# A hybrid decoder layer on eight cores: sixteen raw weight buffers, low parts on one engine, a shorter wait for decay factors, and masked copies over the identity

## The chip, the cores and the metric

One Trainium2 chip, eight cores, one launch. Every core runs the same program on its own inputs: core c gets the rows of x up to and including its own block of 128 tokens, padded in front to 1024, and returns those 128 rows of the output. No core talks to another. The metric is the device time of the slowest core in microseconds (us), the median of several executions.

The engines are named as in the profile: PE is TensorE's matmuls (PEld its weight loads), DVE is VectorE, ACT is ScalarE, POOL is GpSimd, SP is the engine that issues all DMAs here.

## The reference, cut to what matters

```python
def rwkv7_recurrence(r, w, k, v, a, b):
    def step(S, inp):
        rt, wt, kt, vt, at, bt = inp
        sa = jnp.einsum('bhij,bhj->bhi', S, at)
        S = S * wt[:, :, None, :] + sa[..., None] * bt[:, :, None, :] + vt[..., None] * kt[:, :, None, :]
        return S, jnp.einsum('bhij,bhj->bhi', S, rt)
...
def reference(x, ...):
    h = rms_norm(x, attn_norm_g[l])
    z = h @ w_in[l]
    attn_out = sliding_window_attention(q, k, v, attn_sinks[l])
    rwkv_out = rwkv7_time_mix(...)
    x = x + jnp.concatenate([attn_out, rwkv_out], axis=-1) @ w_out[l]
    h = rms_norm(x, mlp_norm_g[l])
    x = x + jnp.square(jax.nn.relu(h @ w_up[l])) @ w_down[l]
    return rms_norm(x, final_norm_g)
```

Everything is float32: 1024 tokens, model width 1024, 8 attention heads and 8 RWKV heads of 64, inner width 4096.

## The kernel before

**Products in two parts.** A float32 operand of a large product is split into a high part (a copy rounded to the matmul's own format, made by ACT) and a low part (operand minus high part). A product is then three passes: high by high, high by low, low by high. For each raw weight block that a DMA brings, ACT writes `wu_hi` or `w_hi`, and DVE or POOL subtracts to get `wu_lo` or `w_lo`.

**Stage 1, the input projection.** 20 units of 128 columns of w_in (`N_IN`), the first 9 for all 1024 tokens (`N_ALL`), the others for the core's last 256. Unit q comes into raw buffer q % 9 (`RAW`). DVE scales what PE leaves in the banks and makes the token shift (`shift`); POOL makes the low part of each unit (`split_unit`), with DVE taking half of it from unit 9 on.

**Stage 2, the recurrence.** 8 tiles of 128 tokens, each of two chunks of 64. Per tile: decay sums `cs`, `dm`; scaled keys `bt` and `kt` (`bt` by POOL in `abk`, after `pc` in `exps` and the product `aa` in `dpe`); `lab` = products of `bt` and `at` under a strict mask; then the inverse of a unit triangular 64 by 64 matrix, for 4 head pairs in each of two groups g, doubled over 6 levels with steps `y1`, `z1`, ... `y5`, `z5` (`LT`, `X`, `XT`, `IY`, `IYL`, `TT`); and the state updates `as`, `u`, `bu` of the tile before, chunk by chunk. In `li` the unit diagonal is added to `LT` and the product with the mask `level[0]` gives the first `XT`: DVE does group 0 and POOL group 1 (lines 1138 and 861).

**Stage 3, output projection and MLP.** 72 pieces of 128 by 1024 weights: 8 `out`, then 32 `up` and 32 `down` in groups of 8. Piece m uses raw buffer (20 + m) % 9, and `w_hi`, `w_lo` buffer m % 4 (`RING`). ACT and the subtracting engine work 3 pieces (`LEAD`) ahead of PE. `on_pool(m)` gives each third piece's `w_lo` to POOL, the others to DVE. Pieces 0 to 6 (`EARLY`) are split while the last tile is still in work.

**What sets the order.** The order is written out by hand: the lists `FIRST`, `BETWEEN`, `ITERATION`, `ITERATION_LAST` and `TAIL` give (step, tile) pairs, and each engine runs its own part of each step in that order, held back only by semaphores. After the last list, each engine loops over the pieces. SP issues its DMAs in order too: the load of piece m waits until the low part of what stood in its buffer has been made (`wait_low`, line 424), which is piece m - 9. Between the ninth and the tenth piece SP waits for the last tile and loads `x2`, the rows for the residual.

**The lines that the text speaks of** (before): `exps` 879 with `need("state", 2 * (t - 1))`, that is, both chunks of tile t - 2 done; `shifted` on POOL 854; `lab` 1122; `split_piece` 664 (ACT), 934 (POOL), 1268 (DVE); `added` 1296 (residual sum); `squared` 1315; `yg` 1260; `var` 930 (POOL's power -0.5). All of DVE's `TT_` calls in these steps show as L1056, POOL's as L839, ACT's as L495. PE's passes of a piece are L1698, L1701 (the one that reads `w_lo`) and L1704; transposes are L1362.

## Time and profile before

| what | value |
|---|---|
| median of 3 runs | 522.7 us (521.81 to 524.56) |
| the profiled execution, time | 522.28 us |
| its span, slowest core | 520.6 us (cores 516.6 to 520.6) |
| busy PE / DVE / POOL / ACT | 90% / 69% / 46% / 43% of the span |
| DMA | 56.01 MB, mean 108 GB/s |

The span is the time from the first to the last instruction on the slowest core; the time of the execution lies 1.68 us above it. Busy shares are over stages that have different limits, so the rows by stage further down matter more than this table. In a row of a timeline, the bracket tells how long the engine sat idle before it and whose instruction ended that.

### The profile page before, as it was taken

The numbers are of one execution on the slowest core, as the hardware profiler recorded it, in microseconds if no ns is written. First come the engines' busy times: TensorE is split into PE (matmuls) and PEld (weight loads), VectorE is DVE, ScalarE is ACT, GpSimd is POOL, SyncE is SP. The second block draws the span as 40 slices with busy tenths as digits, with TensorE's granted clock in tenths as the row PEclk, the third lists the DMA queues.
The fourth block names the chain that finished last, engine by engine and source line by source line (L and its number), as shares of the span: only waits on it lengthen the run. The fifth ranks groups of instructions, "written<-read, shape, count | busy, mean of one in ns | idle before, by whom it ended". The sixth has DMA issues, their size and how long they took to land.

```text
span 520.6 us, 14461 instructions; the slowest of 8 cores (516.6 to 520.6 us)
## 1 busy us (share of the span) xinstructions
PE 468.6 (90%) x6096; PEld 403.1 (77%) x6096; DVE 360.7 (69%) x559; ACT 226.2 (43%) x401; POOL 240.2 (46%) x220
## 2 busy tenths in 40 slices
PE   3999999999998899999999999899996888889884
PEld 2777888888987788889898988688784677678753
DVE  2937344655976879677787877574547699988993
ACT  2770000102251435444445545237424578577752
POOL 4868842323574443554545353620113346456542
PEclk9999999999998999999999999899978799999998
DMA  8994141111631000000000000101205589999951
GB/s 230 250 251 160 42 121 42 41 42 40 196 129 42 3 4 3 4 3 4 4 3 5 3 4 4 42 4 42 89 34 166 172 274 323 327 328 302 342 192 40
DMA packets 16047, 56.01 MB, mean 108 GB/s; under 512 B 2160, under 2 KB 2160, under 8 KB 15984
## 3 DMA queue, kind: packets, MB, share of 16 engines
q1 hardware_dynamic: 15984, 55.09, 33.9%
q8 instruction: 49, 0.80, 0.7%
q14 instruction: 14, 0.11, 0.1%
HBM read 54.56 MB, written 0.52 MB: 106 GB/s over the span
## 4 chain that ended last, share of the span: by engine, by line
PE 61%; DVE 19%; issue 7%; POOL 6%; ACT 4%; DMA 2%; SPq 0%; POOLq 0%; DVEq 0%; ACTq 0%
PE bank L1390 18%; PE bank L1439 15%; DVE w_lo L1056 8%; PE bank L1395 4%; PE bank L1701 4%; PE bank L1704 3%; PE bank L1362 3%; PE bank L1698 3%; PE bank L1645 3%; DMA w_raw<-in_x 2%; POOL bt L839 2%; POOL aa L839 2%; DVE state L1183 2%; ACT w_hi L495 2%; PE bank L1658 1%
## 5 line engine op out<-in xcount | busy, mean ns | idle before, releaser
L1056 DVE TENSOR_TENSOR w_lo<-w_raw,w_hi 128x1024 fp32r<-128x1024 f32 x48 | 88.4, 1881 | 15.1 <-ACT w_hi L495 15.1
L839 POOL TENSOR_TENSOR w_lo<-w_raw,w_hi 128x1024 fp32r<-128x1024 f32 x24 | 63.0, 2626 | 67.6 <-ACT w_hi L495 67.6
L495 ACT ACTIVATE w_hi<-w_raw 128x1024 fp32r<-128x1024 f32 x72 | 75.3, 1059 | 26.9 <-PE bank L1704 24.8
L763 POOL TENSOR_TENSOR wu_lo<-w_raw,wu_hi 128x512 fp32r<-128x512 f32 (+1 forms) x20 | 44.4, 2222 | 56.7 <-ACT wu_hi L495 56.5
L495 ACT ACTIVATE wu_hi<-w_raw 128x1024 fp32r<-128x1024 f32 x20 | 21.0, 1056 | 92.7 <-PE bank L1390 68.7
L1390 PE MATMUL bank<-h_hi,wu_hi 128*128 128x512 f32 x144 | 47.5, 393 | 0.5 <-DVE h_lo L975 0.5
L1439 PE MATMUL bank<-X,LT 64*64 64x64 f32 (+1 forms) x1280 | 47.4, 220 | 0.6 <-DVE zkv L1018 0.5
L1390 PE MATMUL bank<-h_lo,wu_hi 128*128 128x512 f32 x144 | 47.0, 389 | 0.0
L1390 PE MATMUL bank<-h_hi,wu_lo 128*128 128x512 f32 x144 | 46.9, 389 | 0.0
L495 ACT ACTIVATE X<-bank 128x256 f32<-128x256 f32 x64 | 24.5, 384 | 51.7 <-PE bank L1439 49.1
L1439 PEld LDWEIGHTS bank<-X,LT 64*64 64x64 f32 x1280 | 42.1, 134 | 3.9 <-issue 0.8
L1439 PE MATMUL bank<-IY,XT 64*64 64x64 f32 x1024 | 38.3, 220 | 3.5 <-DVE IY L1056 3.5
L1014 DVE TENSOR_TENSOR z_tmp<-bank,rs1b 128x512 f32<-128x512 f32 x18 | 11.7, 688 | 40.4 <-PE bank L1390 40.4
L1439 PEld LDWEIGHTS bank<-IY,XT 64*64 64x64 f32 x1024 | 33.9, 134 | 5.7 <-DVE IY L1056 5.6
L1390 PEld LDWEIGHTS bank<-h_hi,wu_hi 128*128 128x128 f32 x144 | 27.0, 188 | 6.6 <-issue 1.1
L1390 PEld LDWEIGHTS bank<-h_lo,wu_hi 128*128 128x128 f32 x144 | 27.0, 188 | 5.8 <-issue 0.2
L1390 PEld LDWEIGHTS bank<-h_hi,wu_lo 128*128 128x128 f32 x144 | 27.0, 188 | 5.6
L1056 DVE TENSOR_TENSOR IY<-bank,level 128x256 f32<-128x256 f32 x64 | 24.7, 411 | 4.5 <-PE bank L1439 4.1
L1395 PE MATMUL bank<-h_hi,wu_hi 128*128 128x256 f32 x88 | 25.9, 294 | 1.1 <-DVE z_tmp L1018 1.1
L1172 DVE STREAM_TRANSPOSE XT<-X 128x256 f32<-128x256 f32 x48 | 19.1, 424 | 9.0 <-ACT X L495 8.8
L1395 PE MATMUL bank<-h_lo,wu_hi 128*128 128x256 f32 x88 | 25.3, 287 | 0.0
L1701 PE MATMUL bank<-w_lo,u_hi 128*128 128x512 f32 x64 | 20.4, 400 | 5.3 <-DVE w_lo L1056 5.3
(233 smaller groups left out, 1103.5 us busy)
## 6 DMA issues: line engine op xcount, KB each, us to landing
w_raw<-in_w_rest SPq DMA_DIRECT2D x72, 512.0 KB, 7.2
w_raw<-in_w_units SPq DMA_DIRECT2D x20, 512.0 KB, 5.6
w_raw<-in_x SPq DMA_DIRECT2D x8, 512.0 KB, 12.3
x<-in_x_own SPq DMA_DIRECT2D x1, 512.0 KB, 3.9
gf_s<-in_g_final SPq DMA_DIRECT2D x1, 512.0 KB, 9.4
out<-y_out SPq DMA_DIRECT2D x2, 256.0 KB, 2.4
w2a_s<-in_w2a SPq DMA_DIRECT2D x1, 256.0 KB, 13.5
g_s<-in_g SPq DMA_DIRECT2D x1, 256.0 KB, 15.3
```

What stands on the lines that cost most here:

```text
L495: return nc.scalar.activation(o, i, f, **kw)
L763: G.tensor_tensor(flat(wu_lo[n % UNIT_RING][:])[:, c], w_raw[n % RAW][:, c], flat(wu_hi[n % UNIT_RING][:])[:, c].bitcast(F32), ALU.subtrac ...
L839: return G.tensor_tensor(o, a, b, op)
L1056: return V.tensor_tensor(o, a, b, op)
L1172: V.transpose(flat(to[:]), flat(X[g][:])).then_inc(done["XT"], 1)
L1362: return nc.tensor.transpose(to, src, ident[:])
L1390: o = M(ps[2 * (n % 2) + h][:], w[u_][:, k, :], a[:, 2 * h:2 * h + 2, k, :], start=first, stop=last)
L1395: o = M(ps[4 + n % 2][:, 0:2 * P], w[u_][:, k, :], a[:, TILES // 2 - 1, k, :], start=first, stop=last)
L1439: return M(to, w, m, start=True, stop=True)
L1645: o = M(ps[U_BANK][rows(ch), c], TT[t % 2][g][rows(ch), a, :], R_s[rows(ch), h, :], start=True, stop=True, skip_group_check=True)
L1698: M(ps[banks + h][:], hi[:, k, :], wh[:, h * HALF:(h + 1) * HALF], start=first, stop=False)
L1701: M(ps[banks + h][:], hi[:, k, :], wl[:, h * HALF:(h + 1) * HALF], start=False, stop=False)
```

## The change

Seven things change:

1. **Raw buffers.** Seven buffers are added for the pieces of stage 3, in memory that is free by then (three once the first 9 units are done, four once all 20 are). Pieces go round 16 slots in the order `SLOTS`; a load waits for the low part of piece m - 16.
2. **Low parts.** `on_pool` is gone: DVE makes `w_lo` of all 72 pieces, POOL of none.
3. **Decay factors.** In `exps` POOL's `pc` waits for `state` 2t - 3 (one chunk of tile t - 2) in place of 2t - 2.
4. **Masked copies.** `LT` and a new first factor `XT0` hold the identity, written once by POOL in `shifted` (4 copies of 128x256). In each tile DVE copies the bank over `LT` where `strict` is set, and over `XT0` where `level[0]` is set. The products and sums of `li` on DVE and POOL are gone, and step `z1` reads `XT0`.
5. Banks `lab0`, `lab1` are free once `XT0` has been copied; `level[0]` no longer has the identity in it.
6. POOL's power for the second norm stands after the loop over the pieces, which had its low parts in it.
7. Several semaphores are merged into one that counts on (`rs_norm`, `x2_norm`, `fin_norm`, `vr`, `den`), with the same waits.

```diff
-def on_pool(m):
-    return m % 3 == 2
+EXTRA = 7
+SLOTS = [2, 3, 4, 5, 6, 7, 8, 9, 10, 11, 0, 1, 12, 13, 14, 15]
+def slot_of(q):
+    return q % RAW if q < N_IN else SLOTS[(q - N_IN) % len(SLOTS)]
...
             def load_w(q):
-                if q >= RAW:
+                s = slot_of(q)
+                if q >= N_IN + len(SLOTS):
+                    wait_low(sp, q - len(SLOTS))
+                elif s >= RAW:
+                    sp.wait_ge(proj_full, units_done(N_ALL if s < RAW + 3 else N_IN, 2))
+                elif q >= N_IN:
+                    wait_low(sp, s + RAW * ((N_IN - 1 - s) // RAW))
+                elif q >= RAW:
                     wait_low(sp, q - RAW)
...
-            for q in range(1, N_IN + RAW):
+            for q in range(1, N_IN + len(SLOTS)):
                 load_w(q)
...
             def shifted(_):
                 pool.wait_ge(z_ok, N_SHIFT)
+                pool.wait_ge(proj_full, units_done(N_ALL, 2))
+                for g in range(2):
+                    for to in (LT[g], XT0[g]):
+                        G.tensor_copy(to[:], across(ident_c[:], PAIRS)).then_inc(done["unit_diag"], 1)
...
-            def li(t):
-                need("LT", 2 * t + 2)
-                TT_(LT[1][:], LT[1][:], across(ident_c[:], PAIRS), ALU.add).then_inc(done["LI1"], 1)
...
-                TT_(XT[1][:], LT[1][:], across(level[0][:], PAIRS)).then_inc(done["XT1_1"], 1)
...
-                need("state", 2 * (t - 1))
+                need("state", 2 * t - 3)
...
             def split_piece(m):
-                if not on_pool(m):
-                    dve.wait_ge(w_hi_ok, m + 1)
+                dve.wait_ge(w_hi_ok, m + 1)
...
             def lab(t):
-                    TT_(LT[g][:], squares(bank(f"lab{g}")), across(strict[:], PAIRS)).then_inc(done["LT"], 1)
+                    need("unit_diag", 2 * g + 2)
+                    V.copy_predicated(LT[g][:], across(strict[:].bitcast(I32), PAIRS), squares(bank(f"lab{g}")))\
+                        .then_inc(done["LT"], 1)
+                    if t:
+                        wait_full(dve, f"z{g}_1", t - 1)
+                    V.copy_predicated(XT0[g][:], across(level[0][:].bitcast(I32), PAIRS), squares(bank(f"lab{g}")))\
+                        .then_inc(done[f"XT1_{g}"], 1)
...
             def li(t):
-                need("LT", 2 * t + 1)
-                TT_(LT[0][:], LT[0][:], across(ident_c[:], PAIRS), ALU.add).then_inc(done["LI0"], 1)
...
-                TT_(XT[0][:], LT[0][:], across(level[0][:], PAIRS)).then_inc(done["XT1_0"], 1)
                 for g in range(2):
                     need(f"XT1_{g}", t + 1)
-                    V.transpose(flat(X[g][:]), flat(XT[g][:])).then_inc(done["X0"], 1)
+                    V.transpose(flat(X[g][:]), flat(XT0[g][:])).then_inc(done["X0"], 1)
```

**The order of instructions.** At the start of stage 2 on POOL, between the low parts of units 16 and 17 (names with numbers are buffers). Before:

```order
L763 TENSOR_TENSOR wu_lo_166<-w_raw_56,wu_hi_164 128x512
L839 TENSOR_TENSOR kk<-zT,vecs 128x512
L763 TENSOR_TENSOR wu_lo_169<-w_raw_57,wu_hi_168 128x512
L839 TENSOR_TENSOR rn_90<-rn_90,neg_half 128x8
L873 TENSOR_SCALAR aa<-aa 128x512
```

Now:

```order
L890 COPY LT_114<-ident_c 128x256
L890 COPY XT_0_125<-ident_c 128x256
L890 COPY LT_115<-ident_c 128x256
L890 COPY XT_1_126<-ident_c 128x256
L870 TENSOR_TENSOR kk<-zT,vecs 128x512
L793 TENSOR_TENSOR wu_lo_171<-w_raw_57,wu_hi_170 128x512
L870 TENSOR_TENSOR rn_90<-rn_90,neg_half 128x8
L900 TENSOR_SCALAR aa<-aa 128x512
```

Four copies stand ahead of the first `kk`.

On DVE in stage 2, steps `lab`, `lak` and `li` of the second tile. Before:

```order
L1056 TENSOR_TENSOR LT_114<-bank,strict 128x256
L1056 TENSOR_TENSOR LT_115<-bank,strict 128x256
L1056 TENSOR_TENSOR LakT_133<-bank,strict 128x256
L1056 TENSOR_TENSOR LakT_134<-bank,strict 128x256
L1056 TENSOR_TENSOR LT_114<-LT_114,ident_c 128x256
L1056 TENSOR_TENSOR XT_120<-LT_114,level_69 128x256
L1148 STREAM_TRANSPOSE X_118<-XT_120 128x256
L1148 STREAM_TRANSPOSE X_119<-XT_121 128x256
```

Now:

```order
L1140 COPY_PREDICATED LT_114<-strict,bank 128x256
L1144 COPY_PREDICATED XT_0_125<-level_69,bank 128x256
L1140 COPY_PREDICATED LT_115<-strict,bank 128x256
L1144 COPY_PREDICATED XT_1_126<-level_69,bank 128x256
L1068 TENSOR_TENSOR LakT_135<-bank,strict 128x256
L1068 TENSOR_TENSOR LakT_136<-bank,strict 128x256
L1159 STREAM_TRANSPOSE X_118<-XT_0_125 128x256
L1159 STREAM_TRANSPOSE X_119<-XT_1_126 128x256
```

Eight rows as before, but the two that waited for `LT` are gone, and POOL's two with them (`LT_115` and `XT_121`).

On DVE at the end of the last tile, from the group norm (`yc`) to the residual sum (`x`). Before:

```order
L1056 TENSOR_TENSOR yc<-yc,lnw_s 128x512
L1056 TENSOR_TENSOR w_lo_174<-w_raw_55,w_hi_170 128x1024
L1056 TENSOR_TENSOR yc<-yc,rstd_98 128x512
L1056 TENSOR_TENSOR yc<-yc,bv 128x512
L1056 TENSOR_TENSOR m_lo<-bank,m_hi 128x512
L1056 TENSOR_TENSOR w_lo_176<-w_raw_57,w_hi_172 128x1024
L1056 TENSOR_TENSOR w_lo_177<-w_raw_49,w_hi_173 128x1024
L1056 TENSOR_TENSOR w_lo_175<-w_raw_51,w_hi_171 128x1024
L1056 TENSOR_TENSOR w_lo_176<-w_raw_52,w_hi_172 128x1024
L1056 TENSOR_TENSOR x_178<-x_178,bank 128x512 x2
```

Now:

```order
L1068 TENSOR_TENSOR yc<-yc,lnw_s 128x512
L1068 TENSOR_TENSOR w_lo_183<-w_raw_55,w_hi_179 128x1024
L1068 TENSOR_TENSOR w_lo_184<-w_raw_56,w_hi_180 128x1024
L1068 TENSOR_TENSOR yc<-yc,rstd_98 128x512
L1068 TENSOR_TENSOR yc<-yc,bv 128x512
L1068 TENSOR_TENSOR m_lo<-bank,m_hi 128x512
L1068 TENSOR_TENSOR w_lo_185<-w_raw_57,w_hi_181 128x1024
L1068 TENSOR_TENSOR w_lo_186<-w_raw_172,w_hi_182 128x1024
L1068 TENSOR_TENSOR w_lo_183<-w_raw_173,w_hi_179 128x1024
L1068 TENSOR_TENSOR w_lo_184<-w_raw_174,w_hi_180 128x1024
L1068 TENSOR_TENSOR w_lo_185<-w_raw_49,w_hi_181 128x1024
L1068 TENSOR_TENSOR x_187<-x_187,bank 128x512 x2
```

Pieces 5 and 8, which POOL had, stand in DVE's row now: one ahead of `yc<-yc,rstd`, one ahead of the sum.

## Rows read from the trace of the kernel before

**Rows 1.** Windows: length, busy PE, PEld, DVE, ACT, POOL; granted clock, DMA share, GB/s
```profile
186.00:329.00 143.00, 135.31 (x3534) 124.79 (x3532) 109.91 (x270) 67.38 (x170) 64.72 (x71) 1.00 0.02 4
...
407.00:513.00 106.00, 96.26 (x416) 76.12 (x416) 89.97 (x56) 74.02 (x81) 56.43 (x22) 0.98 0.82 269
```

**Rows 2.** Who waited for whom: us in total, times, longest us
```profile
PE bank L1701 <- DVE w_lo L1056: 9.5, 7, 1.4
...
PE bank L1362 <- POOL bt L839: 6.3, 7, 2.4
```

**Rows 3.** Writers of w_lo: duration min/median/max, ns
```profile
L1056 DVE TENSOR_TENSOR w_lo<-w_raw,w_hi x48: 1208/1224/3433, 359.4 to 507.5; 128x1024 fp32r<-128x1024 f32 x48
L839 POOL TENSOR_TENSOR w_lo<-w_raw,w_hi x24: 2352/2476/3264, 371.5 to 508.9; 128x1024 fp32r<-128x1024 f32 x24
```

**Rows 4.** Timeline of DVE, POOL and PE in the MLP
```profile
423.99 3.40 DVE L1056 TENSOR_TENSOR w_lo<-w_raw,w_hi 128x1024 fp32r<-128x1024 f32 x1
...
423.85 2.47 POOL L839 TENSOR_TENSOR w_lo<-w_raw,w_hi 128x1024 fp32r<-128x1024 f32 x1 [1.99 <-ACT w_hi L495]
...
427.45 0.73 PE L1701 MATMUL bank<-w_lo,h_hi 128*128 128x512 f32 x2 [1.42 <-DVE w_lo L1056]
```

**Rows 5.** A window of the MLP; its piece loads from 430: count, KB, us to landing
```profile
475.00:485.00 10.00, 9.41 (x41) 7.18 (x39) 9.21 (x4) 7.67 (x8) 7.40 (x3) 1.00 1.00 327
...
w_raw<-in_w_rest SPq DMA_DIRECT2D x41, 512.0 KB, 8.0
```

**Rows 6.** Timeline, end of the last tile to the residual sum
```profile
390.23 2.35 POOL L839 TENSOR_TENSOR w_lo<-w_raw,w_hi 128x1024 fp32r<-128x1024 f32 x1
...
388.34 1.06 ACT L495 ACTIVATE w_hi<-w_raw 128x1024 fp32r<-128x1024 f32 x1 [0.20 <-PE bank L1704]
...
390.36 2.77 DVE L1056 TENSOR_TENSOR yc<-yc,rstd 128x512 f32<-128x512 f32 x1 [0.47 <-POOL rstd L839]
...
401.05 1.06 ACT L495 ACTIVATE w_hi<-w_raw 128x1024 fp32r<-128x1024 f32 x1 [0.31 <-PE bank L1704]
...
403.96 1.27 DVE L1056 TENSOR_TENSOR x<-x,bank 128x512 f32<-128x512 f32 x2
```

**Rows 7.** Timeline of POOL, start of stage 2; POOL's earlier copies
```profile
L779 POOL COPY IYL<-ident_c x2: 396/396/397, 4.9 to 5.3; 128x256 f32<-128x256 f32 x2
...
141.82 1.49 POOL L839 TENSOR_TENSOR kk<-zT,vecs 128x512 f32<-128x512 f32 x1
...
146.31 1.81 POOL L763 TENSOR_TENSOR wu_lo<-w_raw,wu_hi 128x512 fp32r<-128x512 f32 x1 [3.00 <-ACT wu_hi L495]
```

**Rows 8.** Timeline of a steady tile: DVE, POOL, PE
```profile
205.63 0.68 DVE L1056 TENSOR_TENSOR kt<-k,e 128x512 f32<-128x512 f32 x1
...
205.89 1.09 POOL L839 TENSOR_TENSOR pc<-pe,pm 128x4 f32<-128x4 f32 x2 [3.86 <-DVE state L1183]
...
207.83 1.12 PE L1439 MATMUL bank<-TT,IYL 64*64 64x32 f32 x32 [0.36 <-DVE IYL L1160]
209.60 0.66 PE L1362 MATMUL bank<-ident,bt 128*128 128x128 f32 x4 [0.65 <-POOL bt L839]
```

**Rows 9.** The same steps for the second tile, whose pc has no wait for a state
```profile
182.01 1.75 DVE L1119 SCALAR_TENSOR_TENSOR at<-kk,xw 128x512 f32<-128x512 f32 x1
...
181.62 1.59 POOL L839 TENSOR_TENSOR bt<-aa,e 128x512 f32<-128x512 f32 x1
...
184.67 1.12 PE L1439 MATMUL bank<-TT,IYL 64*64 64x32 f32 x32 [0.65 <-DVE IYL L1160]
185.72 0.66 PE L1362 MATMUL bank<-ident,bt 128*128 128x128 f32 x4
```

**Rows 10.** DVE's lab and li of a steady tile, and PE's y1
```profile
258.69 0.76 DVE L1056 TENSOR_TENSOR LT<-bank,strict 128x256 f32<-128x256 f32 x2 [2.96 <-PE bank L1439]
...
261.44 0.77 DVE L1148 STREAM_TRANSPOSE X<-XT 128x256 f32<-128x256 f32 x2
...
262.65 0.27 PE L1439 MATMUL bank<-X,LT 64*64 64x64 f32 x1
```

More of the change, by code:

```diff
@@ L160, with loads_before @@
 EARLY = 7
+SLOTS = [2, 3, 4, 5, 6, 7, 8, 9, 10, 11, 0, 1, 12, 13, 14, 15]
+def slot_of(q):
+    return q % RAW if q < N_IN else SLOTS[(q - N_IN) % len(SLOTS)]
+def loads_before(q):
+    s = slot_of(q)
+    units = sum(u % RAW == s for u in range(min(q, N_IN)))
+    return (1 <= s <= TILES) + units + max(q - N_IN, 0) // len(SLOTS)
 TURN = 3
-def on_pool(m):
-    return m % 3 == 2
 def units_done(n, parts):
@@ L256, in build @@
         at = [at0, r("at1", block)]
-        r.at += 4 * HALF
+        XT0 = [r(f"XT0_{i}", square) for i in range(2)]
         B_tok = [r(f"B_tok{i}", toks) for i in range(2)]
@@ L301, in build, with at_byte @@
                  for ap in (rs1b[:], z_tmp[1][:, 1:]) for j in range(2)]
+        def at_byte(name, offset):
+            return nc.alloc_sbuf_tensor_at(name, [P, D], F32, offset=offset)
+        w_raw += [at_byte(f"w_raw{RAW + i}", LATE_AT + 4 * KB4 + KB4 * i) for i in range(2)]
+        w_raw.append(at_byte(f"w_raw{RAW + 2}", LATE_AT + 13 * KB4))
+        w_raw.append(at_byte(f"w_raw{RAW + 3}", LATE_AT + 17 * KB4))
+        w_raw.append(at_byte(f"w_raw{RAW + 4}", LATE_AT + 19 * KB4))
+        w_raw += [at_byte(f"w_raw{RAW + 5 + i}", STAGE_2_END + KB4 * i) for i in range(2)]
         xs = w_raw[1:1 + TILES]
@@ L424, in wait_low @@
         def wait_low(eng, q):
-            m = q - N_IN
-            if m < 0 or on_pool(m):
-                eng.wait_ge(low_pool, min(q + 1, N_IN) + sum(on_pool(j) for j in range(m + 1)))
-                if N_ALL <= q < N_IN:
+            if q < N_IN:
+                eng.wait_ge(low_pool, q + 1)
+                if q >= N_ALL:
                     eng.wait_ge(low_half_v, q - N_ALL + 1)
             else:
-                eng.wait_ge(low_v, sum(not on_pool(j) for j in range(m + 1)))
+                eng.wait_ge(low_v, q - N_IN + 1)
         def wait_raw(eng, q):
-            eng.wait_ge(raw_in[q % RAW], 16 * (q // RAW + (2 if q % RAW else 1)))
+            eng.wait_ge(raw_in[slot_of(q)], 16 * (loads_before(q) + 1))
         def run(steps):
@@ L479, in _ @@
             sp.dma_start(x2[:], x_own_in).then_inc(x_own_in_ok, 16)
-            for q in range(N_IN + RAW, N_IN + PIECES):
+            for q in range(N_IN + len(SLOTS), N_IN + PIECES):
                 load_w(q)
@@ L1261, in yg @@
                 need("yn3", 1)
-                need("rstd", 1)
+                need("vr", VAR_ROOT)
                 TT_(yh, yh, spread(rstd8[:], HEAD)).then_inc(done["yn4"], 1)
@@ L1590, in level_z @@
                         if k < LEVELS - 1:
-                            eight(f"z{g}_{k}", t, lambda to, a, c: product(to, XT[g][c, a, :], IY[g][c, a, :]))
+                            eight(f"z{g}_{k}", t, lambda to, a, c: product(to, (XT if k > 1 else XT0)[g][c, a, :], IY[g][c, a, :]))
                         else:
```

118 lines of the change are left out of this document (53 added, 65 removed).

## The prediction

> **What bounds the kernel now.** I read the windows by stage first. PE is busy 135.31 of 143.00 us in the steady part of the recurrence and 96.26 of 106.00 us in the MLP [rows 1]. So PE is the bound of both, and a gain is worth only what it takes out of PE's idle time. The list of waits says who ends that idle time: in the MLP `w_lo` from DVE, 7 times, 9.5 us together, no wait over 1.4 us; at PE's transposes of `bt`, POOL, 7 times, 6.3 us, the longest 2.4 us [rows 2]. 96.26 + 9.5 is the whole MLP, so nothing else holds PE there.
>
> Why is `w_lo` late? On DVE one takes 1.22 us in the median but up to 3.43 us; on POOL the median is 2.48 us [rows 3]. The timeline shows when it is long: a DVE `w_lo` that starts at 423.99, just behind POOL's at 423.85 (2.47 us), takes 3.40 us, about POOL's rest and then its own time; PE stands 1.42 us until 427.45 [rows 4]. The two engines exclude each other on this subtraction, so the third that POOL takes off costs DVE nearly as much as it saves.
>
> **The change part by part.** The sum is made against the profiled execution's own 522.28 us, 0.4 us under the median of 522.7.
>
> *All low parts on DVE.* The MLP's 64 pieces need at most 64 x 1.22 = 78 us [rows 3]. Four squares and eight `u_lo` halves are added; taken as four more of 1.22 us and eight of half that, they make 10 us. 88 us is under PE's 96.26 us [rows 1], and the ring of four leaves DVE about three pieces ahead. So I let all seven waits go: **-9.5 us**. DVE would then be busy nine tenths of the stage, and what is late next is a `w_lo` behind a square, which waits for ACT's relu. If half the waits stay at those turns, the term is -4.8.
>
> *Sixteen raw buffers.* ACT does not wait for a load even now: the waits ahead of a `w_hi` end with PE, as in rows 6. But the DMA engines are fully busy at 327 GB/s, that is 1.60 us for 524,288 bytes, and a load lands 8.0 us after its issue [rows 5]. With the waits gone a piece is used every 96.26 / 64 = 1.50 us, faster than 1.60. Over the 45 or so pieces that are issued at that pace the queue falls 45 x 0.1 = 4.5 us behind, so landing grows to some 12.5 us. Nine buffers would give 9 x 1.50 = 13.5 us, hardly enough; sixteen give 24 us. So this edit is the cover of the first: **0 us** with it. The rate at which it would no longer hide the loads: landing has to grow by 16 us over 45 pieces, 0.36 us each, so 1.86 us a piece or 282 GB/s.
>
> The row shows 327 GB/s at full DMA share [rows 5]. The Trainium skill (HBM Reference, Specifications (TRN2)) gives each core about 358 GB/s when both cores of a pair stream, which no row here reaches; an estimate from that page's figure is 1.46 us a piece, and the queue would then not fall behind at all. The term is 0 by either.
>
> *End of the last tile.* `yc` by `rstd` takes 2.77 us from 390.36, because POOL starts piece 5 at 390.23 [rows 6]. Now DVE does piece 5 itself: its `w_hi` is there at 389.40, DVE comes free at 389.89 (0.47 us before this row), ends piece 5 at 391.1 and this product at 391.75 in place of 393.13: **-1.4 us** (0, if `rstd` ends later, to -2.1, all that lies over an uncontended 0.69). PE waits for that row's result. Then pieces 8, 9 and 10 stand ahead of the residual sum, which starts at 403.96 now. `w_hi` of piece 10 is ready at 402.11 [rows 6]; plus 1.22 gives 403.33: **-0.6 us** (0 to -1.85, DVE free as soon as that `w_hi` is).
>
> *Copies of the identity.* POOL's two earlier copies of this size took 0.396 us each [rows 7]; four take 1.6 us plus gaps. They stand ahead of `kk` at 141.82, which ACT waits for; then ACT's `wu_hi` releases POOL at 146.31, and from there to `bt` POOL is the chain, with PE idle 2.4 us at its end [rows 2, 7]. Nothing hides them: **+1.8 us** (0 if DVE's side of that chain is later than I read it, to 2.5, if they stretch as POOL's longest `w_lo` does, 3.26 to 2.35 us [rows 3]).
>
> *Decay factors.* In tiles 2 to 7 `pc` sits 3.86 us for the state; PE then waits 0.65 us for `bt` [rows 8]. Six such waits, 3.9 us, seem to be the gain. But the second tile, which never had this wait, shows what comes instead: `bt` (181.62, 1.59 us) falls on DVE's `at`, which takes 1.75 us in place of 0.68, and PE waits 0.65 us for `IYL` and none for `bt` [rows 8, 9]. In a steady tile POOL comes free at 202.03 (3.86 us before 205.89); with half a us for `pe`, `pc` starts at 202.55. From `pc` to PE's release by `bt` it takes 3.7 us now (205.89 to 209.60), so `bt` would end at 206.25, in the middle of `kt` (205.63 now, 0.68 us). In rows 9 the DVE instruction ends 0.55 us behind `bt`, so `kt` ends at 206.8 in place of 206.3, and `IYL` and `z5` are 0.5 us late too. PE starts `z5` at 208.3 and the transposes 1.05 us behind it, as in rows 9, at 209.35 in place of 209.60. **-0.25 x 6 = -1.5 us**. Ends: -3.9 if nothing collides, +3 if the 0.5 us are lost in full and nothing is gained.
>
> Here a rule speaks against the edit. The trace shows the collision at first hand: 1.75 us for `at` beside `bt` [rows 9]. The Trainium skill (SBUF — State Buffer, Who interferes with whom) says that DVE with two SBUF inputs and GpSimd hold a shared port pair for a whole instruction, and that the other one "fully blocks". By that rule POOL's `aa` could hold DVE too, which makes the +3 end of this term; taken at its word for `w_lo` it is also why -9.5 is possible.
>
> *Masked copies.* `lab` and `li` of DVE take from 258.69 to 262.21, and PE starts `y1` at 262.65 behind its own work [rows 10]: 0.44 us of slack, so what is saved there is hidden by PE. The masked copy is in no row. Nearest is the product of the same bank by a mask, 0.38 us; four of these, 0.75 for `LakT` and 0.77 for the transposes make 3.04 us. PE is held only if a copy takes over (3.96 - 1.52) / 4 = 0.61 us. I take the nearest row's 0.38: **0 us**. A gain is excluded by the slack; the upper end is 0.76 us a copy (twice that row), which costs 0.6 us in each of seven tiles, +4.2. The semaphores merged, the `level` mask and the place of the second norm's power cost nothing: POOL has nothing else to do in the MLP.
>
> **Sum.** -9.5 - 1.4 - 0.6 + 1.8 - 1.5 = -11.2: 522.28 becomes 511.1, and with the 0.4 to the median **511.5 us**.
>
> **The rivals.**
> - *The recurrence gives nothing or loses* because POOL and DVE collide, or the masked copies run over their slack. For it: rows 9. Against: PE is still not reached in rows 10. Decay term 0 to +3: 513 to 516.
> - *The turns of the MLP stay.* DVE is full, and squares wait for ACT. For: all idle time is at these turns. Against: a DVE of 88 us in 96. -4.8 in place of -9.5: 516.2.
> - *The loads become the bound.* For: DMA share 1.00. Against: sixteen buffers of lead. At 1.75 us a piece nothing; at 280 GB/s about what the waits cost now: 516 to 520.
> - *Slower: the masked copy is a slow instruction.* In `lab`, four times a tile, with PE behind it. It decides from 0.61 us on, at 4 x 7 = 28 us for each further us. At 1.1 us it costs 13.7 us and eats all: 525. For: no row shows it. Against: it moves as much as a product does.
> - *No change:* POOL's share of `w_lo` did not matter, PE's waits come from ACT. Against: rows 4 name DVE, and the long one starts with POOL's. 522.
>
> **Chances.** The forecast 0.66; recurrence 0.14; turns 0.10; loads 0.03; slow masked copy 0.04; no change 0.03. The range goes from 507.5 (the recurrence term at -3.9, the clock granted in full) to 516.5, which takes in the first two rivals. A measurement of this kernel can tell about 0.5% from no change. Faster by more: 0.92, with the loads' case mostly in it; within: 0.04; slower: 0.04.
>
> **What would show it.** In the MLP's window PE idles under 1 us and the list has no `PE <- DVE w_lo` of 9 us; DVE's `w_lo` has a maximum near 1.3 us. Loads land later than 8.0 us, and ACT never waits for one. The masked copy takes about 0.4 us. `pc` no longer waits for a state, `kt` takes over 0.68 us, and a steady tile is 0.25 us shorter. `kk` of the first tile starts 1.7 us later. The forecast is wrong if the MLP is still over 100 us long, or if a steady tile is longer than before.

## The result and the profile after

| kernel | median | ratio to before, 95% interval |
|---|---|---|
| before | 522.7 us | 1 |
| changed | 510.1 us (5 runs) | 0.9755 [0.9726, 0.9784] |
| changed, on another chip, beside the last experiments | 512.6 us (7 runs) | 0.9750 [0.9708, 0.9792] |

The change is faster by 2.4%, 12.8 us. 511.5 was predicted, with 507.5 to 516.5 as the range. The total lies in the range, but two of its steps did not come out: the MLP gave 14.2 us where its term was 9.5, and the edit of the decay factors, which was to give 1.5 us, costs time. The profiled execution took 509.28 us. Some executions of every kernel are a few per cent longer at a lower granted clock on one core or more; the ratios leave them out, so I compare ratios and not medians, and of the traces only that of experiment 2 is from such an execution (531.1 us, its core 0 at half clock from 328.8 to 359.5 us).

The page of the changed kernel, its slowest core: busy time of each engine, then PE's busy share and its granted clock, in tenths, in 40 slices of the span.

```profile
span 507.6 us, 14437 instructions; the slowest of 8 cores (500.2 to 507.6 us)
...
PE 468.8 (92%) x6096; PEld 407.3 (80%) x6096; DVE 352.6 (69%) x583; ACT 225.8 (44%) x401; POOL 162.7 (32%) x183
...
PE   3899999999989989999999999979999889999994
...
PEclk9799999999998979899999899989996899999999
```

POOL went from 46% to 32%, DVE stayed at 69%: it took over 24 low parts, and its total still fell, from 360.7 to 352.6 us, as its 72 low parts take 85.6 us together where its 48 took 88.4. What to look at next is the clock line: in the recurrence (slices 13 to 26) this core has dips in slices 13, 15, 17 and 23.

**The MLP.** The writers of `w_lo` (ns min/median/max), answering [rows 3]:

```profile
L1068 DVE TENSOR_TENSOR w_lo<-w_raw,w_hi x72: 1212/1221/1227, 364.3 to 496.0; 128x1024 fp32r<-128x1024 f32 x72
```

Not one of 72 is stretched, where 3.43 us was the longest. The windows of the changed kernel, core 6: the whole MLP, and ten us of it with all DMA engines busy (columns as in [rows 1]); then the piece loads from 430 on, with us to landing.

```profile
408.50:500.40 91.90, 91.76 (x416) 75.34 (x416) 83.00 (x77) 73.72 (x81) 0.56 (x1) 1.00 0.82 275
```

```profile
475.00:485.00 10.00, 10.00 (x49) 8.33 (x48) 9.40 (x9) 9.11 (x11) 0.00 (x0) 1.00 0.99 366
```

```profile
w_raw<-in_w_rest SPq DMA_DIRECT2D x32, 512.0 KB, 11.8
```

PE idles 0.1 us in 91.9, against 9.7 of 106.0 [rows 1]. So the MLP is 14 us shorter, though only 9.5 us of waits stood in the list [rows 2]. The second row is one window of 10 us; over 55 us with all DMA engines busy the rate is 334 GB/s:

```profile
430.00:485.00 55.00, 55.00 (x254) 45.43 (x253) 51.73 (x47) 46.18 (x51) 0.00 (x0) 1.00 0.99 334
```

PE's own waits of the whole run, answering [rows 2]:

```profile
PE bank L1372 <- DMA w_raw<-in_x: 10.1, 4, 7.5
PE bank L1449 <- DVE IYL L1171: 6.9, 7, 2.5
PE bank L1449 <- DVE IY L1068: 2.9, 9, 0.8
PE bank L1372 <- DVE x L1068: 1.8, 1, 1.8
```

`PE <- DVE w_lo` is gone. `PE <- POOL bt` is down to one wait of 1.0 us, but `PE <- DVE IYL` is 6.9 us now, and one of these waits is 2.5 us long.

**The masked copies** (ns min/median/max), and behind them the product that they replace, of the kernel before:

```profile
L1140 DVE COPY_PREDICATED LT<-strict,bank x16: 428/441/452, 160.8 to 337.3; 128x256 f32<-128x256 int32 x16
...
L1144 DVE COPY_PREDICATED XT<-level,bank x16: 428/434/444, 161.1 to 337.6; 128x256 f32<-128x256 int32 x16
...
L1056 DVE TENSOR_TENSOR LT<-bank,strict x16: 406/416/425, 160.1 to 331.8; 128x256 f32<-128x256 f32 x16
```

0.44 us for a copy, under the limit of 0.61. The 0.38 taken was half of a row that joins two products; a product by itself takes 0.42 us. Instructions of both kinds start 0.33 to 0.34 us one behind the other, so a masked copy costs DVE what the product did.

**A steady tile**, timeline of core 6 (start, us), answering [rows 8]:

```profile
205.48 0.54 POOL L870 TENSOR_TENSOR pc<-pe,pm 128x4 f32<-128x4 f32 x2 [0.95 <-ACT pm L525]
205.97 1.28 POOL L870 TENSOR_TENSOR aa<-aa,kk 128x512 f32<-128x512 f32 x1
207.33 1.27 POOL L870 TENSOR_TENSOR bt<-aa,e 128x512 f32<-128x512 f32 x1
...
208.12 1.02 DVE L1068 TENSOR_TENSOR kt<-k,e 128x512 f32<-128x512 f32 x1
...
210.66 1.12 PE L1449 MATMUL bank<-TT,IYL 64*64 64x32 f32 x32 [0.70 <-DVE IYL L1171]
...
211.71 1.11 PE L1372 MATMUL bank<-ident,bt 128*128 128x128 f32 x4
```

`pc` waits for ACT, no longer for a state. `bt` now runs into `kt`, which takes 1.02 us in place of 0.68, and PE starts `z5` after 0.70 us of idle time in place of 0.36; the transposes of `bt` follow at once. That is the picture predicted. The last row also shows something that was not: the transposes take 1.11 us where they took 0.66. Two tiles as windows, core 6 and then core 7:

```profile
185.91:211.71 25.80, 24.83 (x591) 22.78 (x590) 17.97 (x45) 11.16 (x28) 8.83 (x10) 0.90 0.01 3
```

```profile
183.77:207.27 23.50, 22.53 (x594) 20.84 (x590) 17.96 (x45) 11.15 (x28) 8.81 (x10) 1.00 0.01 3
```

DVE, ACT and POOL did the same work in both, to 0.02 us; PE took 2.30 us longer, with a mean granted clock of 0.90. So part of that tile ran at the lower of the two levels (1.2 GHz, not 2.4): the granted clock is 0.5 until 191.2, and again from 211.7 on, which is where the transposes of 1.11 us lie.

**The last tile** (timeline of core 7) has the 2.5 us wait:

```profile
321.56 1.29 POOL L870 TENSOR_TENSOR rt<-zo,e 128x512 f32<-128x512 f32 x1
...
321.67 1.74 DVE L1068 TENSOR_TENSOR kt<-k,e 128x512 f32<-128x512 f32 x1
322.93 1.59 POOL L870 TENSOR_TENSOR e<-zo,k 128x512 f32<-128x512 f32 x1
323.32 1.75 DVE L1131 SCALAR_TENSOR_TENSOR at<-kk,xw 128x512 f32<-128x512 f32 x1
...
325.99 1.12 PE L1449 MATMUL bank<-TT,IYL 64*64 64x32 f32 x32 [2.49 <-DVE IYL L1171]
```

In the last tile POOL has two more products behind `bt`: `rt`, and `e1` made anew from `zo` and `k2`, which only a core's own 128 rows need (steps `abk` and `own_rk`). Since POOL no longer waits, `rt` falls on DVE's `kt` and the new `e1` on `at`; both are stretched by over one us, and PE stands 2.49 us.

**The same, as numbers.** I take the start of PE's transposes of `bt` as each tile's mark. On cores whose clock stays up in that stretch all kernels of this study fall on a few values (with one exception, whose reason is open: in experiments 7 and 8 the fourth of the five middle periods is 0.3 us shorter):

| period between marks, us | before | changed |
|---|---|---|
| first to second tile | 26.44 | 26.42 |
| each of the next five | 23.88 | 23.50 |
| last | 24.40 | 25.81 |

So the shorter wait gives 5 x 0.38 = 1.9 us, takes 1.41 back in the last tile, and its net at full clock is -0.5 us. From the first to the last of all these transposes (the length of which the expectations speak) it is 171.7 to 172.1 us on all cores before, and now 170.2 (core 7) to 176.4 (core 6); the cores above 170.2 all had a low clock for a while.

**The account** from core 7 of before to core 6 of the changed kernel, the slowest of each: first mark +0.7 (157.8 to 158.5), from first to last mark +4.3, from there to the MLP's first pass -3.6, the MLP from its first to its last pass -14.2, the end -0.1. Together -12.9, where the spans differ by 13.0.

### The profile page after: what moved, and what is told of

Read it like the earlier page. It is cut to its first block, busy times and chain, and to the rows that moved or that the text cites. A ratio compares the mean times of both kernels' runs of the same rounds, so it can differ in the third digit from the quotient of the medians.

```text
span 507.6 us, 14437 instructions; the slowest of 8 cores (500.2 to 507.6 us)
## 1 busy us (share of the span) xinstructions
PE 468.8 (92%) x6096; PEld 407.3 (80%) x6096; DVE 352.6 (69%) x583; ACT 225.8 (44%) x401; POOL 162.7 (32%) x183
## 4 chain that ended last, share of the span: by engine, by line
PE 52%; issue 23%; DVE 13%; POOL 2%; ACT 1%; DVEq 0%; POOLq 0%; ACTq 0%
PE bank L1449 18%; PE bank L1400 16%; PE bank L1405 4%; PE bank L1372 3%; PE bank L1655 3%; PE bank L1621 2%; DVE w_lo L1068 2%; DVE state L1194 2%; PE bank L1668 1%; DVE XT L1183 1%; PE bank L1645 1%; DVE TT L1183 1%; DVE at L1131 1%; PE bank L1634 1%; DVE dm L1068 1%
## 5 line engine op out<-in xcount | busy, mean ns | idle before, releaser
L1068 DVE TENSOR_TENSOR w_lo<-w_raw,w_hi 128x1024 fp32r<-128x1024 f32 x72 | 85.6, 1222 | 5.9 <-ACT w_hi L525 3.1
L850 POOL TENSOR_TENSOR ss<-ss,neg_half 128x1 f32<-128x1 f32 (+1 forms) x3 | 2.8, 925 | 109.6 <-DVE ss L1356 92.1
L870 POOL TENSOR_TENSOR rn<-rn,neg_half 128x8 f32<-128x8 f32 x8 | 13.3, 1669 | 56.2 <-DVE rn L1091 56.2
L1405 PE MATMUL bank<-h_hi,wu_lo 128*128 128x256 f32 x88 | 25.5, 290 | 0.0
```

What stands on the lines that cost most here:

```text
L870: return G.tensor_tensor(o, a, b, op)
L1068: return V.tensor_tensor(o, a, b, op)
L1405: o = M(ps[4 + n % 2][:, 0:2 * P], w[u_][:, k, :], a[:, TILES // 2 - 1, k, :], start=first, stop=last)
```

## The experiments

All edits are to the changed kernel unless said. Their time is given as ratio to the kernel before.

**1. The old wait back.**

```diff
-                need("state", 2 * t - 3)
+                need("state", 2 * (t - 1))
```

> The changed kernel with one thing put back: POOL's decay factors (pc) wait for both chunks of tile t - 2 again. Theory A, the prediction's: the shorter wait is worth 0.25 us in each of tiles 2 to 7. So pc sits some 3.9 us for the state again, kt (1.01 us beside bt in the changed kernel) is back at 0.68, PE waits for bt 7 times (6 us) in place of IYL, and from PE's first to its last transpose of bt it takes 171.7 us on a core whose granted clock stays high, where the changed kernel has 170.2. Time +1.5 us over the changed kernel's 510.1: 511.6, ratio to before 0.979. Theory B: the stretches at half clock that the changed kernel shows inside the recurrence on most cores (up to three, 6 us on core 6) come from the new place of PE's wait, and with the old wait they go. Then the slowest core has 171.7 where it had 176.4, and the kernel is faster than the changed one: 506 to 508. Theory C: the wait is worth nothing either way, 510.

Measured: 507.7 us, 0.9728 [0.9701, 0.9755]. Theory A falls: without the shorter wait the kernel is not slower but, if anything, faster (the two intervals overlap). The time is in B's range. Periods go back to 23.88 and 24.39. The windows from 329 to 337 show what follows the last tile's wait. Core 3 of the changed kernel:

```profile
329.00:337.00 8.00, 7.25 (x153) 5.89 (x149) 4.67 (x13) 1.80 (x5) 0.88 (x2) 0.80 0.01 3
```

and core 3 with the old wait:

```profile
329.00:337.00 8.00, 6.61 (x168) 5.54 (x166) 4.20 (x11) 2.28 (x7) 4.66 (x6) 1.00 0.21 69
```

Granted clock 0.80 and 1.00: behind the wait of 2.5 us PE runs at half clock for a while on all eight cores of the changed kernel, and on none here.

**2. The shorter wait alone, in the kernel before.** The same line, the other way round.

> The kernel before with one edit only: the shorter wait for the decay factors. Theory A: this edit brings the stretches at half clock. The recurrence is at 170.2 on a core that has none and up to 176 on one that has three; the slowest core decides, so the kernel is slower than before by 2 to 3 us: 524 to 525, ratio 1.004 to 1.006. POOL's w_lo in the MLP and everything else as before. Theory B: it is the two edits together (masked copies and the short wait) that bring them; alone the short wait gives the predicted -1.5: 520.8, ratio 0.997.

Measured: 524.6 us, 1.0055 [1.0030, 1.0079]. The time is theory A's, and B's 0.997 is outside the interval: alone, too, this edit costs 0.3 to 0.8%, though at full clock its periods are 23.50 five times and 25.81 (core 7), 0.5 us less than before in sum. All eight cores have the stretch at half clock at the last tile's wait, and two have stretches inside the recurrence, where A expected them on more.

**3. `pc` behind `bt`.** POOL computes the decay factors after `bt` in `abk`, no longer ahead of `aa`.

```diff
             def exps(t):
...
-                need("state", 2 * t - 3)
-                TT_(pc[b][:, 0::CHUNKS], pe_[b][:, 0::CHUNKS], pm[b][:, 1::CHUNKS]).then_inc(done["pc"], 1)
...
             def abk(t):
...
                 TT_(bt[:], aa[:], e2[:]).then_inc(done["bt"], 1)
+                need("state", 2 * t - 3)
+                TT_(pc[b][:, 0::CHUNKS], pe_[b][:, 0::CHUNKS], pm[b][:, 1::CHUNKS]).then_inc(done["pc"], 1)
```

> The changed kernel with the short wait, but POOL computes pc behind bt in place of ahead of aa. Theory A: bt then ends before DVE reaches kt or at least earlier, POOL's chain to bt is 1.1 us shorter, kt and at are 0.68 us again, PE waits neither for bt nor (over 0.36 us) for IYL; the recurrence gains 0.3 to 0.6 us in each of 7 tiles: 167 to 168.5 us on a core without a stretch at half clock. If the clock stretches come from the collision's 0.70 us wait, they go too: 504 to 506. Theory B: the stretches come whenever PE's idle time lies where the short wait puts it (ahead of z5, none ahead of the transposes of bt), collision or not: the recurrence still shows one to three of them on most cores, 508 to 510. Theory C: pc late makes the state of the tile late (DVE's state waits for pc): 511 or more.

Measured: 506.9 us, 0.9713 [0.9686, 0.9740]. This is theory A in the steady tiles: they take 23.19 us, and 168.4 us from first to last mark on the core with a full clock. But the last tile keeps its 25.82 us and its stretch at half clock on all cores, and `kt` and `at` are 1.75 us there. The time lies between the two ranges (504 to 506 and 508 to 510). That the last tile keeps its loss was in neither theory: it has nothing to do with the place of `pc`.

**4. `pc` behind `bt`, and the old wait.** Both edits together. The control, the changed kernel itself, ran on the same chip.

> The changed kernel with pc behind bt (as in the run before) and also the old wait for both chunks. Theory A: what costs is not the length of the wait but what stands behind it; once pc is behind bt, nothing that PE needs soon waits for a state, and the old wait costs nothing: ratio 0.971 as with the short wait, a tile at full clock 168.4 to 169.0 us for the whole recurrence, PE's wait ahead of z5 0.39 us. Theory B: the short wait still gains because xw of the next tile and the second norm stand behind pc on POOL: 1 to 2 us more than with the short wait, ratio 0.973 to 0.975.

> The changed kernel itself, unedited, on the same chip as the three others, as their control. Its ratio to the kernel before was 0.9755 on another chip; 0.974 to 0.977 is expected. If the stretches at half clock are as they were, most cores show one to three inside the recurrence and the longest recurrence is 174 to 177 us; if this is chance and no property of the kernel, they may all be near 172.

Measured: 504.1 us, 0.9629 [0.9588, 0.9669]; the control 0.9750 [0.9708, 0.9792]. Neither theory had this: the old wait is not free but a gain of 0.8% on top of experiment 3 (which ran on another chip; experiment 8, on the same chip, differs by the wait and by early copies that gain nothing, and has 0.9716), and the kernel beats both the one before (by 3.7%) and the changed one (by 1.2%). A steady tile of it, timeline of core 0:

```profile
228.11 1.27 POOL L870 TENSOR_TENSOR bt<-aa,e 128x512 f32<-128x512 f32 x1
229.22 0.71 DVE L1068 TENSOR_TENSOR kt<-k,e 128x512 f32<-128x512 f32 x1
229.47 1.12 POOL L870 TENSOR_TENSOR pc<-pe,pm 128x4 f32<-128x4 f32 x2
229.85 0.68 DVE L1131 SCALAR_TENSOR_TENSOR at<-kk,xw 128x512 f32<-128x512 f32 x1
...
231.44 1.12 PE L1449 MATMUL bank<-TT,IYL 64*64 64x32 f32 x32 [0.39 <-DVE IYL L1171]
...
232.50 0.66 PE L1372 MATMUL bank<-ident,bt 128*128 128x128 f32 x4
```

`bt` ends 0.16 us after `kt` has started, and `kt` takes 0.71 us. `pc` (128x4) lies beside `kt` and `at` and does not stretch them; it is itself longer there, 1.12 us for its two instructions, where it took 0.36 in the last tile of experiment 3, and PE waits neither 0.70 us for `IYL` nor 0.65 for `bt`. The last tile takes 23.69 us: there the old wait holds POOL, and with it `rt`, back until `kt` and `at` are done (on core 0 `at` ends at 323.78 and `rt` starts at 323.79). In the kernel before the wait did that too, unseen.

All kernels of the study side by side. The periods are those of cores whose clock stayed up in that stretch; the last columns count the cores whose clock was low for some time in that stretch, and the us of it in the mean of all eight cores.

| kernel | ratio | steady | last | low, 165 to 320 | low, 320 to 345 |
|---|---|---|---|---|---|
| before | 1 | 23.88 | 24.40 | 2 cores, 0.9 us | 2 |
| changed | 0.9755 | 23.50 | 25.81 | 7, 6.0 | 8 |
| the same again | 0.9750 | 23.50 | 25.81 | 8, 7.2 | 8 |
| 1 old wait | 0.9728 | 23.88 | 24.39 | 2, 0.9 | 0 |
| 2 short wait alone | 1.0055 | 23.50 | 25.81 | 2, 1.7 | 8 |
| 3 `pc` behind `bt` | 0.9713 | 23.19 | 25.82 | 2, 1.3 | 8 |
| 4 that, old wait | 0.9629 | 23.19 | 23.69 | 3, 1.3 | 0 |
| 5 old scores | 0.9753 | 23.50 | 25.82 | 6, 5.5 | 8 |
| 6 old scores, `pc` behind `bt` | 0.9773 | 23.19 | 25.83 | 3, 1.3 | 8 |
| 7 early copies, old wait | 0.9723 | 23.88 | 24.40 | 6, 2.6 | 0 |
| 8 early copies, `pc` behind `bt` | 0.9716 | 23.19 | 25.82 | 2, 0.9 | 8 |
| 9 third of low parts on POOL | 1.0079 | 23.50 | 25.80 | 7, 3.8 | 8 |
| 10 nine buffers | 0.9792 | 23.50 | 25.80 | 5, 3.8 | 8 |
| 11 low parts on DVE alone | 0.9774 | 23.88 | 24.39 | 2, 0.9 | 2 |

The last column is clear: with the short wait 72 of 72 cores have PE's wait of 2.5 us in the last tile and run at half clock for a while, which begins at the earliest 1.4 us before that wait's end and at the latest 1.9 us after it; with the old wait no core has such a wait, and 4 of 40 run at half clock there. In the column before it the six kernels with the short wait and `pc` first have 35 of 48 cores and 4.7 us a core; the four with the old wait and `pc` first 12 of 32 and 1.3 us; the four with `pc` behind `bt` 10 of 32 and 1.2. Inside the recurrence nearly all of these stretches are 3.4 us long, and one costs a tile 1.0 to 1.5 us (24.77 on core 2 of the changed kernel where 23.50 is usual). Behind the last tile 22 of the 72 are 6.8 us and longer, 19 of these in the kernels with `pc` behind `bt` and the short wait. The kernel is timed by its slowest core: its longest way from first to last mark is 172.1 to 173.4 us with the old wait and `pc` first, 174.5 to 178.4 with the short one, 170.2 to 172.1 with `pc` behind `bt` and the short wait, and 167.7 in experiment 4.

**5. The old way to the scores.** Product with `strict`, sum with the identity, product with `level[0]`, half on POOL; no copies of the identity.

```diff
-                    V.copy_predicated(LT[g][:], across(strict[:].bitcast(I32), PAIRS), squares(bank(f"lab{g}")))\
+                    TT_(LT[g][:], squares(bank(f"lab{g}")), across(strict[:], PAIRS)).then_inc(done["LT"], 1)
...
+                TT_(LT[0][:], LT[0][:], across(ident_c[:], PAIRS), ALU.add).then_inc(done["LI0"], 1)
...
+                TT_(XT[0][:], LT[0][:], across(level[0][:], PAIRS)).then_inc(done["XT1_0"], 1)
```

> The changed kernel with the scores made the old way: DVE's product with the strict mask, then the sum with the identity and the product with level[0], group 0 on DVE and group 1 on POOL; no copies of the identity. Theory A, the prediction's: saved or added work here lies in PE's slack of 0.44 us, so the recurrence keeps its length, and what is left is the four copies that no longer stand ahead of kk: the first transposes of bt on PE come 1.2 us earlier (the difference that the two traces show there). Time 510.1 - 1.2 = 508.9. Theory B: the slack is gone since the shorter wait for the decay factors, the masked copies free POOL and DVE where they are now on the path, and without them each of tiles 1 to 7 is 0.2 to 0.5 us longer: 510.3 to 512.5, the longer product of z1 behind XT1 visible as a wait of PE for XT or IY.

Measured: 509.1 us, 0.9753 [0.9729, 0.9777]. Steady tiles take 23.50 us with and without masked copies, as theory A has it, and B falls. The 1.2 us of the identity copies are within the noise of the time.

**6. The same with `pc` behind `bt`.**

> The changed kernel with pc behind bt and the scores made the old way (product, sum with the identity, product with level[0], half on POOL; no copies of the identity). Theory A: the masked copies are worth nothing in the recurrence (170.0 with the old way, 170.2 with masked copies at full clock, both with pc first), so that only the copies of the identity go: 506.1, ratio 0.970, recurrence at full clock 168.4 to 168.9. Theory B: with pc behind bt POOL has its old li products (0.9 us and more of 128x256) between other steps and DVE has two more operations where PE's wait ahead of z5 is now only 0.39 us; then the recurrence is 0.2 us a tile longer: 508, ratio 0.9735, and the masked copies are worth 1.4 us there.

Measured: 0.9773 [0.9721, 0.9824]. The time is above what both theories said; its wide interval holds B's 0.9735 and not A's 0.970. The trace speaks against B's reason: steady tiles of 23.19 us, as with masked copies. The profiled execution, at 506.5 us, was the shortest; in the others one core or more had a lower mean clock, and why this kernel has more of that is open.

**7, 8. The identity copies earlier,** ahead of `split_unit(14)`, where POOL stands idle; once with the old wait, once with `pc` behind `bt`.

```diff
             for n in range(4, Q0 + AHEAD):
+                if n == Q0:
+                    pool.wait_ge(proj_full, units_done(N_ALL, 2))
+                    for g in range(2):
+                        for to in (LT[g], XT0[g]):
+                            G.tensor_copy(to[:], across(ident_c[:], PAIRS)).then_inc(done["unit_diag"], 1)
                 split_unit(n)
```

> The changed kernel with the old wait for both chunks, and POOL's four identity copies moved ahead of the low part of the fifteenth unit, where POOL stands idle for 2.9 us. Theory A: the copies are then hidden; kk of the first tile starts as early as before, PE's first transposes of bt come about 0.9 us earlier than in the changed kernel (157.9 mean over cores there, 157.0 with no copies at all), and the time is that of the run with the old wait less 0.9: 506.8, ratio 0.971. Theory B: the first tile's start is set by something else, and nothing changes: 507.7. With it goes a check of the clock: as in the other run with the old wait, at most one stretch at half clock a core between the second and the last tile.

> The changed kernel with pc behind bt and the four identity copies ahead of the low part of the fifteenth unit. Theory A: the copies ahead of kk cost 0.7 to 0.9 us (first transposes of bt at 157.2 with the copies early, 157.0 with no copies, 158.0 behind them, means over the cores), which adds to the gain of pc: 506.0 to 506.2, ratio 0.9695. Theory B: 0.8 us at the start of the recurrence is lost again to where the stretches at half clock fall, which shifts the slowest core by more: 505 to 508, and the comparison can't tell it from pc behind bt alone (0.9713).

Measured: 0.9723 [0.9686, 0.9760] and 0.9716 [0.9676, 0.9756]; without the early copies 0.9728 and 0.9713. Each interval holds the values of both its theories, so the time shows no gain and excludes none of 0.9 us. The first mark (mean over the cores) is at 157.25 and 157.6 with early copies; 157.4 to 158.6 in the seven kernels with the copies ahead of `kk`, mean 158.1; 156.6 to 157.1 in the five without any, mean 156.8. So the copies cost 1.3 us at the start, and about half of it is left when they are moved. At most one low stretch a core was expected in experiment 7, and none has more; but six of the eight cores have that one, so the old wait makes these stretches rarer and doesn't exclude them.

**9. Each third low part on POOL again,** sixteen buffers kept.

```diff
+def on_pool(m):
+    return m % 3 == 2
...
```

> The changed kernel, sixteen buffers, with each third w_lo made by POOL again. Theory A: the exclusion of DVE and POOL is the cause, and moving the low parts is nearly the whole gain. DVE's w_lo goes up to 3.3 us again, PE waits for w_lo some 7 times (9 us), the MLP takes 104 to 106 us where it took 91.8, yc by rstd is held by piece 5 again; time 522 to 524, no better than the kernel before. Theory B: the waits of before came from late loads as much as from POOL, so that with sixteen buffers the turns of POOL cost half: MLP 98 us, 516. Theory C (the sizes of my prediction): 9.5 + 1.4 + 0.6 = 11.5 us over the changed kernel, 521.6.

Measured: 526.3 us, 1.0079 [1.0058, 1.0100], slower even than the kernel before and above what all three theories said (524 at most). The writers of `w_lo`:

```profile
L1090 DVE TENSOR_TENSOR w_lo<-w_raw,w_hi x48: 1206/1226/3433, 361.7 to 509.4; 128x1024 fp32r<-128x1024 f32 x48
L877 POOL TENSOR_TENSOR w_lo<-w_raw,w_hi x24: 2357/2494/3272, 373.9 to 510.8; 128x1024 fp32r<-128x1024 f32 x24
```

From PE's first to its last pass on `u_lo` it takes 78.0 us, as before (77.9), against 67.5 in the changed kernel; PE waits 9.6 us for `w_lo`, 7 times. The mechanism is theory A's: sixteen buffers do nothing for these waits. Beside the other edits, moving the low parts is worth 3.2% or 17 us, and with a third of the low parts on POOL all other edits together cost 0.8%. With the low parts on DVE alone (experiment 11) the other edits gain 0.2%, which is within the noise; where this difference of 1% comes from no run shows.

**10. Nine buffers.**

```diff
-SLOTS = [2, 3, 4, 5, 6, 7, 8, 9, 10, 11, 0, 1, 12, 13, 14, 15]
+SLOTS = [2, 3, 4, 5, 6, 7, 8, 0, 1]
```

> The changed kernel with nine raw buffers for the pieces in place of sixteen. Theory A, the prediction's: sixteen buffers are only the cover of the first edit. A piece is used every 1.43 us in the changed kernel's MLP, nine buffers are 12.9 us, and the loads landed 9.2 us after their issue in the median, so that nine are just enough or a little short: MLP 0 to 2 us longer than 91.8 us, time 510 to 512. Theory B: the loads' own pace is the bound without the lead. At the 1.60 us a piece of 327 GB/s the last 45 pieces would take 72 in place of 64 us, with 5 to 8 us of it as waits of ACT for w_raw; time 515 to 518. In B the changed kernel's gain in the MLP is in good part the buffers'. Both: recurrence unchanged, w_lo on DVE at 1.22 us.

Measured: 0.9792 [0.9764, 0.9820], 0.4% or 2 us over the changed kernel, though the intervals overlap. The waits from 407 to 505 us (us in total, times, longest):

```profile
ACT w_hi L525 <- DMA w_raw<-in_w_rest: 12.8, 26, 1.5
...
PEld bank L1711 <- DVE w_lo L1068: 3.5, 6, 0.9
```

ACT waits for a load 26 times, which it never does with sixteen. The passes on `u_lo` take 70.0 to 72.7 us, in place of 67.5 on every core. So the loss is clear in the trace, the time is in A's range (510 to 512, as 0.9792 x 522.7 = 511.8), and the mechanism is B's, at about half B's price.

**11. Low parts on DVE alone,** in the kernel before, nine buffers.

```diff
 def on_pool(m):
-    return m % 3 == 2
+    return False
```

> The kernel before with one edit only: DVE makes all 72 low parts, nine raw buffers. Theory A: this edit alone is more than the whole gain, since with sixteen buffers and all other edits but this one the time was 526. With nine buffers and the other edits it was 511.4 (ratio 0.979), of which the shorter wait for the decay factors costs 2.4 and the copies of the identity about 0.9. So 508 to 511, ratio 0.972 to 0.979; from PE's first to its last pass on u_lo 70 to 72.7 us (with nine buffers beside the other edits) against 77.9 before; recurrence 171.7 us from first to last transpose of bt as before, with one clock stretch at most. Theory B: the masked copies give time back in the recurrence (170.5 with them and the old wait, 171.7 to 172.1 before), so that without them it is 1.3 us more: 510 to 511. Prediction's sizes: 522.3 - 11.5 = 510.8.

Measured: 510.0 us, 0.9774 [0.9748, 0.9801]: 11.8 us, in the range of both theories, between which the trace has to decide. `u_lo` 69.5 to 73.9 us. Theory B's 1.3 us for the masked copies falls: from first to last mark it takes 170.5 us on two cores here without them, the value of experiment 1 with them. The 171.7 us of before, with which I had compared, had a stretch at half clock near 156 us in it on most cores.

## Why the prediction was right, and where it was not

- **Low parts on DVE, -9.5: right in its mechanism,** which experiments 9 and 11 show, and too small. The MLP is 14.2 us shorter. The step that was mis-sized is the reading that PE's 96.26 busy us are its own work, so that only the 9.5 us of waits can go: the same 416 passes are busy for 91.76 us now. Two rows of the kernel before that I had not used, of its waits and of its MLP's first 27.7 us, tell what was in the 4.5 us more:

```profile
PEld bank L1701 <- DVE w_lo L1056: 12.6, 7, 1.9
```

```profile
407.20:434.90 27.70, 26.28 (x109) 21.19 (x110) 22.12 (x17) 21.16 (x25) 13.96 (x7) 0.92 0.75 241
```

First, the clock: a mean granted clock of 0.92 is about 2.2 us of 27.7 lost (0.08 x 27.7). The traces of the changed kernel confirm the price. On its cores whose clock stays up from the first pass to the last (2, 5, 6 and 7) the MLP takes 91.7 to 91.8 us; on cores 0, 1 and 4, with 3.2 to 3.4 us at half clock, 93.2 to 93.4; on core 3, with 6.1 us, 94.6. Core 0:

```profile
405.90:499.30 93.40, 93.35 (x416) 76.49 (x416) 83.26 (x76) 73.88 (x80) 0.55 (x1) 0.98 0.84 270
```

That is 0.46 us for each us at half clock, so 2.1 us for the 4.6 us of core 7 before. It is a difference of these two cores, and not all the edit's. Second, the stalls themselves: what is left is 12.1 us, where the list of PE's waits has 9.5 and that of its weight loads 12.6. The ends of matmuls are modelled and can cover part of a stall; that this is the rest is argued from the rows.
- **Sixteen buffers, 0 as cover of the first:** right in kind. Loads land at 11.8 us and ACT never waits for one. That 11.8 is near the 12.5 worked out is in part luck: a piece is used every 1.43 us (91.8 / 64) and not 1.50, and the loads take 1.57 us and not 1.60. With nine buffers the passes on `u_lo` take 2.5 to 5.2 us more (experiment 10), and the time is about 2 us longer, at the edge of the noise.
- **The rate of the loads.** Before, the row showed 327 GB/s at full DMA share [rows 5]; now single windows of 10 us show 305 to 366, and 55 us together 334. The Trainium skill (HBM Reference, Specifications (TRN2)) gives about 358 GB/s per core; of these windows one lies above it, the mean below. The bound of 1.60 us a piece was nearly right: 334 GB/s is 1.57 us.
- **End of the last tile, -1.4 and -0.6:** `yc` by `rstd` takes 0.68 us in place of 2.77, and from the last mark to the end of that product it is 1.2 us less. From there to the residual sum it is 2.0 us less and not 0.6. The 1.4 us more lie, as I read it, in PE's clock, and reach DVE through the ring of four: on core 7 of before the granted clock is 0.5 from 394.7 to 398.1, and the pairs of passes behind a wait of 3.01 us took 1.05 to 1.22 us each until then, later ones 0.62; on core 6 of the changed kernel that wait is 0.15 us, the clock is up from 395.9 on, and the pairs behind it take 0.62 to 0.73. No run took this apart.
- **Copies of the identity, +1.8:** +1.3 in the mean of the cores. The four take 1.9 us (141.32 to 143.18), but `kk` behind them only 1.04 in place of 1.49.
- **Decay factors, -1.5: this step failed.** In the steady tiles it was right, and too small: 0.38 us a tile and not 0.25. I had multiplied by six. The last tile is not like the others: two more products stand behind `bt` on POOL, and they fall on `kt` and `at`, +1.41 us. The upper end of +3 was there for a collision, but at the wrong place. And what PE's clock does behind idle time was in no term: at full clock the net is -0.5 us, but the time grows by 0.3 to 0.8% (experiment 2).
- **The rule on the ports.** Beside `rt` and `e1` of POOL, `kt` and `at` took 1.74 and 1.75 us where 0.68 is usual. The Trainium skill (SBUF — State Buffer, Who interferes with whom) has a DVE instruction with two SBUF inputs contend with a GpSimd instruction that reads SBUF, for a port pair that is "an exclusive lock"; the trace agrees for products of 128x512, where DVE's starts 0.11 us behind `rt` and grows by 1.06 us, about what is left of `rt`'s 1.29. By that rule I had feared for `aa`; where it started 0.11 us behind DVE's `k`, in experiments 3 and 4, it was `aa` itself that grew, from 1.27 to 1.72 us.
- **Masked copies, 0:** right. 0.44 us each, and the tile is the same with and without them (experiments 5, 6 and 11). The 0.38 us of the nearest row was a misreading (it is half of a joined row, one product takes 0.42); the limit of 0.61 was far enough off for it not to matter.
- **The rival "the recurrence gives nothing or loses",** which had 0.14, is what happened in the recurrence. It did not show in the total because the MLP term was too small by 4.7 us: two errors of the sum cancelled, and that the total came within 1.5 us of the forecast is luck. In the account of the two slowest cores the recurrence is 5.8 us longer than its term (+4.3 against -1.5), the MLP 4.7 us shorter, the end of the last tile 1.6 us shorter (-3.6 against -2.0) and the start 1.1 us earlier (+0.7 against +1.8).

Open: why the clock falls inside the recurrence more often with the short wait. The kernels with a wait of 0.70 us ahead of `z5` show it most and those with 0.36 or 0.39 us least, but experiment 2 has the 0.70 us wait and only two cores, and experiment 7 has 0.36 and six. No experiment separated the size of that wait from its place. For the 2.5 us wait of the last tile the case is shown, by 72 cores with it and 40 without.

## What to carry to other kernels

A wait that looks useless may be what keeps two engines apart: before it is shortened, list what stands behind it on its engine in every iteration, the first and the last above all, and lay each against the other engine's timeline. If a small operation waits, move it behind the urgent work and leave the wait alone; here that gave 1.2% over the changed kernel, where shortening the wait lost 0.3 to 0.8%. Work taken off a second engine that shares a path with the first pays twice if the first has room, and more than the list of waits for matmuls says: read the weight loads' waits too, and the granted clock of the stretch.
